# Two decay levels in one score product, an fp32r gate product, and key heads in steps of four halves

### Which function is being tuned?

```python
u = rmsnorm(h, g_mix)
z = u @ w_in                     # hq, hf, hi, hg | gq, gk, gv, gr, ga (ga: 16 columns)
# GLA heads: causal short conv and silu on gq, gk, gv; decay factor from a product of rank 16
log_alpha = log_sigmoid(ga @ w_gla_gate + b_gla_gate) / 16
# both groups, with b the running sum of the log decay, for every head
scores[t, s] = sum_c q[t, c] * k[s, c] * exp(b[t, c] - b[s, c])      # s <= t
out = scores @ v + (q * exp(b)) @ state
# per-head norm, gate; then
h += concat(out_hgrn2, out_gla) @ w_out
h += relu(rmsnorm(h) @ w_up)**2 @ w_down
h += sigmoid(rmsnorm(h) @ w_pg) * (p @ w_pp)
return rmsnorm(h)
```

### Which lines change?

- Two levels share one product: the keys of level 2r and of 2r+1 stand side by side as 128 columns, the queries too, and one 128x128 product per head gives both levels in its two diagonal quarters. A group of heads has three such products and the diagonal one, in place of six and one. Two `copy_predicated` of 64 partitions place them. The last 64 tokens' values are copied to the other half of the partitions (`values_twice`), since `A` now has scores in both.
- The level work of the third group moves from GpSimd to VectorE.
- The decay product (`alpha`) takes fp32r operands; high and low parts of the 16 rows lie in different partition groups, so that one product of K = 128 gives the sum of all. ScalarE and VectorE make the parts.
- The GLA key heads follow one another every four halves rather than three; the first tap and the bias of a key head move from VectorE to ScalarE.
- The sum of squares is folded to 512 columns on VectorE, so that one ones-product is left of four.
- The take-overs of the four PSUM banks wait for a signal of each bank, not for the whole half.

```diff
@@ -63,7 +62,8 @@
 N_COLS = C_CONV + CONV * 16
 
 K_IDENT, K_ONES, K_FOLD, K_MASK = 0, P, 2 * P, 2 * P + OWN
-N_CONST = K_MASK + (LEVELS + 1) * OWN
+LEVEL_PAIRS = LEVELS // 2
+N_CONST = K_MASK + (LEVEL_PAIRS + 1) * OWN
 
 
...
@@ -94,10 +94,11 @@
 GATE_STEPS = ((2, 3, 4, 5, 6),) * 3 + ((2, 4, 5, 7, 8),)
 
 
-VALUE_STEPS = (2, 4, 6, 3, 5, 8, 10)
+KEY_SPACE = 4
+VALUE_STEPS = (2, 4, 6, 3, 5, 8, 11)
 HG_STEPS = (VALUE_STEPS, (2, 5, 8, 4, 7, 9, 11))
 HG_SPACE = (3, 2)
-FOLD_AT = {1: H_PAIR[2] + 5, 2: H_PAIR[3] + 5, 3: H_PAIR[4] + 5, 4: H_PAIR[5] + 6, 5: H_PAIR[6] + 3, 6: H_OUT + 3}
+FOLD_AT = {1: H_PAIR[2] + 4, 2: H_PAIR[3] + 5, 3: H_PAIR[4] + 5, 4: H_PAIR[5] + 6, 5: H_PAIR[6] + 3, 6: H_OUT + 3}
 RING = 6
 SCRATCH = 256
...
@@ -299,6 +307,10 @@
 
         b7, b6 = BANK7.index, BANK6.index
 
+        def bank_value(p, j):
+
+            return (bank_done, 3 * p + j + 1) if j < 3 else (half_done, H_PAIR[p] + (16 if p else 15))
+
         def col(c):
             return cols[:, c:c + 1]
 
@@ -325,6 +337,34 @@
 
         def zt(j, first=0, n=S):
             return z[:, j, PAD + first:PAD + first + n]
+
+        def level_subs(engine, G, r):
+
+            if r == 0:
+                for i in range(2):
+                    engine.wait_ge(hk_dve[i] if G else gk_dve[i], 12 * G if G else 16)
+            if r or G:
+                engine.wait_ge(lv_made, 2 * (LEVEL_PAIRS * G + r))
+            for e in range(2):
+                half = 1 << (2 * r + e)
+                b = flat(b_own[:, :, :]).rearrange("q (n c) -> q n c", c=2 * half)
+                last = engine.tensor_tensor(
+                    flat(decay[:, e, :, :]).rearrange("q (n c) -> q n c", c=2 * half), b,
+                    b[:, :, half - 1:half].broadcast_to([P, 4 * OWN // (2 * half), 2 * half]), ALU.subtract)
+            last.then_inc(lv_made, 1)
+
+        def level_products(engine, G, r):
+
+            engine.wait_ge(lv_exp, LEVEL_PAIRS * G + r + 1)
+            if r == 0 and G:
+                engine.wait_ge(b7_free, b7(f"fold{G + 2}") + 1)
+                engine.wait_ge(b6_full, b6(f"scores{G - 1}.{LEVEL_PAIRS}") + 1)
+            elif r:
+                engine.wait_ge(b6_full, b6(f"scores{G}.{r}") + 1)
+            for out, own in ((kl, k_own[:, :, OWN:]), (ql, q_own[:, G % 2, :, :])):
+                last = engine.tensor_tensor(out.rearrange("q h (e t) -> q e h t", e=2),
+                                            own.unsqueeze(1).broadcast_to([P, 2, 4, OWN]), decay[:, :, :, :], ALU.mult)
+            last.then_inc(lv_made, 1)
 
         def gate_add(engine, c):
 
...
@@ -562,10 +569,10 @@
 
             for j in range(GLA_HEADS):
                 gla_keys(j)
-            for G in range(len(LEVELS_AT)):
-                for lv in range(LEVELS):
-                    level_sub(G, lv)
-                    level_products(G, lv)
+            for G in range(2):
+                for r in range(LEVEL_PAIRS):
+                    level_subs(pool, G, r)
+                    level_products(pool, G, r)
             for c in range(PG_GROUPS - 1):
                 gate_add(pool, c)
                 pool.tensor_tensor(group(sq, c), group(h, c), group(h, c), ALU.mult).then_inc(g_sq, 1)
...
@@ -658,6 +675,11 @@
                 s, n = j % 2, j // 2
                 act.wait_ge(gk_dve[s], 8 * n + 5)
                 act.activation(t[:, s, 2, :], t[:, s, 2, :], ACT.Exp).then_inc(gk_act[s], 1)
+                act.wait_ge(b6_full, b6(f"alpha{j}") + 1)
+                act.activation(t[:, s, 3, :], ps[:, 6, :], ACT.Identity, bias=col(C_BG + j)).then_inc(b6_free, 1)
+
+            def gla_decay(j):
+                s, n = j % 2, j // 2
                 act.wait_ge(b6_free, b6(f"alpha{j}") + 1)
                 soft(t[:, s, 1, :], t[:, s, 3, :], gk_act[s], 8 * n + 4)
 
...
@@ -728,13 +750,15 @@
                 act.wait_ge(gate_dve, 3 * n + 1)
                 act.activation(gate_e[:, :, :], gate_e[:, :, :], ACT.Exp).then_inc(gate_act, 1)
 
-            def level_exp(G, lv):
-                half = 1 << lv
+            def level_exp(G, r):
                 scale = 1.0 / GATE_NORM if G == 0 else 1.0
-                d = flat(decay[:, :, :]).rearrange("q (n c) -> q n c", c=2 * half)
-                act.wait_ge(lv_pool, 2 * (LEVELS * G + lv) + 1)
-                act.activation(d[:, :, 0:half], d[:, :, 0:half], ACT.Exp, scale=-scale)
-                act.activation(d[:, :, half:], d[:, :, half:], ACT.Exp, scale=scale).then_inc(lv_exp, 1)
+                act.wait_ge(lv_made, 2 * (LEVEL_PAIRS * G + r) + 1)
+                for e in range(2):
+                    half = 1 << (2 * r + e)
+                    d = flat(decay[:, e, :, :]).rearrange("q (n c) -> q n c", c=2 * half)
+                    act.activation(d[:, :, 0:half], d[:, :, 0:half], ACT.Exp, scale=-scale)
+                    last = act.activation(d[:, :, half:], d[:, :, half:], ACT.Exp, scale=scale)
+                last.then_inc(lv_exp, 1)
 
             def query_exp(G):
                 for i in range(2):
...
@@ -783,6 +807,13 @@
                 if p >= 2 and i == 0:
                     own_copy(p - 1)
                 if p == 1:
+                    if i == 3:
+                        act.wait_ge(code_evac, 1)
+                        act.activation(code_r, code[:, :], ACT.Copy).then_inc(code_hi, 1)
+                if p == 0 and i == 9:
+                    act.wait_ge(wa_landed, 16)
+                    act.activation(w_alpha_r, w_alpha[:, :], ACT.Copy).then_inc(wa_hi, 1)
+                if p == 1:
                     if i == 0:
                         ln_exp(rs_u[:, :], t[:, 0, 0, :], b7_free, b7("stat") + 1, rs_act, 0)
                         gq_copy()
...
@@ -1044,12 +1083,12 @@
                 v.wait_ge(rs_dve, 4)
                 v.wait_ge(init_pool, 1)
                 for j in range(4):
-                    v.wait_ge(half_done, H_PAIR[p] + (16 if p else 15))
+                    v.wait_ge(*bank_value(p, j))
                     v.tensor_tensor(zt(j), ps[:, j, :], rs_u[:, :], ALU.mult).then_inc(z_evac, 1)
 
-            def conv(j, c, dst, src, n, step, count):
...
@@ -1059,19 +1098,13 @@
 
             def gla_key1(j):
                 s, n = j % 2, 8 * (j // 2)
-                v.wait_ge(z_evac, j + 1)
-                if n:
-                    v.wait_ge(gk_dve[s], n)
-                    v.wait_ge(gk_pool[s], 2 * (j // 2))
-                conv(j, 4 + j, t[:, s, 0, :], lambda i: z[:, j, i:i + S], S, gk_dve[s], n)
+                conv(j, 4 + j, t[:, s, 0, :], lambda i: z[:, j, i:i + S], S, gk_dve[s], n, first=1)
 
             def gla_key2(j):
                 s, n = j % 2, j // 2
                 v.wait_ge(gk_act[s], 8 * n + 3)
                 v.scalar_tensor_tensor(t[:, s, 2, :], t[:, s, 0, :], 0.0, t[:, s, 1, :], ALU.min, ALU.subtract)\
                     .then_inc(gk_dve[s], 1)
-                v.wait_ge(b6_full, b6(f"alpha{j}") + 1)
-                v.tensor_scalar(t[:, s, 3, :], ps[:, 6, :], col(C_BG + j), None, ALU.add).then_inc(b6_free, 1)
 
             def scans(n, j, src, dst, step):
 
...
@@ -1168,6 +1201,19 @@
                 v.wait_ge(half_done, H_CODE + 2)
                 v.tensor_tensor(code[:, :], ps[:, 6, :], rs_u[:, :], ALU.mult).then_inc(code_evac, 1)
 
+            def alpha_weights_lo():
+
+                v.wait_ge(wa_hi, 1)
+                for row in (0, 4 * RANK):
+                    w = slice(row, row + 2 * RANK)
+                    v.tensor_tensor(w_alpha_r[w, :], w_alpha[w, :], w_alpha_r[w, :].bitcast(F32), ALU.subtract)\
+                        .then_inc(wa_lo, 1)
+
+            def alpha_code_lo():
+                v.wait_ge(code_hi, 1)
+                v.tensor_tensor(code_r[0:4 * RANK, :], code[0:4 * RANK, :], code_r[0:4 * RANK, :].bitcast(F32),
+                                ALU.subtract).then_inc(code_lo, 1)
+
             def gq_add():
                 v.wait_ge(gq_act, 2)
                 for i in range(2):
...
@@ -1238,10 +1284,20 @@
                 v.wait_ge(b6_free, m)
                 if n == 0 and G:
                     v.wait_ge(b6_full, b6(f"out{G}") + 1)
-                lv = n - 1 if n else LEVELS
-                mask = const[:, K_MASK + lv * OWN:K_MASK + (lv + 1) * OWN].bitcast(I32)
-                v.copy_predicated(A[:, :, :], over_heads(mask), by_head(ps[:, scores_bank(G, n), 0:4 * OWN]))\
-                    .then_inc(b6_free, 1)
+                mask = const[:, K_MASK + (n or 4) * OWN - OWN:K_MASK + (n or 4) * OWN].bitcast(I32)
+                scores_out = ps[:, scores_bank(G, n), :]
+                for e in range(0 if n else 1, 2):
+                    w = slice(e * OWN, (e + 1) * OWN)
+                    out = scores_out[w, :].rearrange("q (h c) -> q h c", c=P)[:, :, w] if n else \
+                        scores_out[w, 0:4 * OWN].rearrange("q (h c) -> q h c", c=OWN)
+                    last = v.copy_predicated(A[w, :, :], mask[w, :].unsqueeze(1).broadcast_to([OWN, 4, OWN]), out)
+                last.then_inc(b6_free, 1)
+
```

(85 more changed lines are left out.)

97 lines of the change are left out of this document (45 added, 52 removed).

### What does the profiler show before the change?

One profiled execution on the slowest core, in us unless ns is written; L12 is line 12 of the kernel. 1 busy time (PEld: TensorE's weight loads), 2 busy tenths in 40 slices (PEclk: granted clock), 3 DMA queues, 4 the chain that ended last, 5 costly groups with the idle time before them and its releaser, 6 DMA issues.

```text
span 934.9 us, 12754 instructions; the slowest of 8 cores (928.8 to 934.9 us)
## 1 busy us (share of the span) xinstructions
PE 840.7 (90%) x3784; PEld 631.2 (68%) x3784; DVE 724.2 (77%) x844; ACT 604.0 (65%) x773; POOL 85.7 (9%) x92
## 2 busy tenths in 40 slices
PE   9999999999999999999788899998999777777784
PEld 6888778888878888887766565656566445444552
DVE  4757988866766645577599999999998777777895
ACT  6634665635556543575477888898986666666683
POOL 0000232400000033003300000000000000000033
PEclk9999999999999999999999999999999999999998
DMA  8945434434443433499999999999999999999980
GB/s 272 331 144 180 136 135 136 148 125 147 136 167 109 162 136 135 137 309 327 342 335 340 332 340 342 339 335 339 340 338 338 340 338 336 346 337 338 341 280 25
DMA packets 34259, 236.31 MB, mean 253 GB/s; under 512 B 3824, under 2 KB 4080, under 8 KB 6160
## 3 DMA queue, kind: packets, MB, share of 16 engines
q1 hardware_dynamic: 34048, 234.98, 74.8%
q10 hardware_dynamic: 144, 0.52, 0.2%
HBM read 234.96 MB, written 0.52 MB: 252 GB/s over the span
## 4 chain that ended last, share of the span: by engine, by line
PE 46%; DVE 12%; DMA 12%; SPq 10%; issue 10%; ACT 6%; POOL 1%; DVEq 0%; ACTq 0%; POOLq 0%
SPq L498 10%; DVE lo L982 8%; DMA raw<-in_w_down 7%; PE ps L1579 7%; PE ps L1581 6%; PE ps L1580 6%; ACT w_hi L596 4%; DMA raw<-in_w_pg 4%; PE ps L1574 3%; PE ps L1576 3%; PE ps L1575 3%; PE ps L1565 2%; PE ps L1566 2%; PE ps L1752 2%; PE ps L1786 2%
## 5 line engine op out<-in xcount | busy, mean ns | idle before, releaser
L982 DVE TENSOR_TENSOR lo<-raw,w_hi 128x1024 fp32r<-128x1024 f32 x433 | 521.7, 1243 | 124.9 <-ACT w_hi L596 122.7
L596 ACT ACTIVATE w_hi<-raw 128x1024 fp32r<-128x1024 f32 x435 | 443.0, 1052 | 119.7 <-DMA raw<-in_w_down 47.1
L1786 PE MATMUL ps<-w_hi,a_stat 128*128 128x512 f32 x256 | 109.6, 428 | 40.9 <-DVE lo L982 40.9
L1579 PE MATMUL ps<-u,w_hi 128*128 128x512 f32 x320 | 128.0, 400 | 3.9 <-DVE lo L982 3.5
L1581 PE MATMUL ps<-u,lo 128*128 128x512 f32 x320 | 125.5, 392 | 0.0
L1580 PE MATMUL ps<-u,w_hi 128*128 128x512 f32 x320 | 125.4, 392 | 0.0
L1752 PE MATMUL ps<-w_hi,x_stat 128*128 128x512 f32 x256 | 110.4, 431 | 13.7 <-DVE lo L982 11.8
L1786 PEld LDWEIGHTS ps<-w_hi,a_stat 128*128 128x128 f32 x256 | 47.9, 187 | 89.8 <-issue 83.8
L1753 PE MATMUL ps<-lo,x_stat 128*128 128x512 f32 x256 | 102.1, 399 | 0.0
L1787 PE MATMUL ps<-lo,a_stat 128*128 128x512 f32 x256 | 100.6, 393 | 0.0
L1752 PEld LDWEIGHTS ps<-w_hi,x_stat 128*128 128x128 f32 x256 | 49.0, 192 | 58.4 <-issue 51.7
(11 more groups left out here) (222 smaller groups left out, 1023.7 us busy)
## 6 DMA issues: line engine op xcount, KB each, us to landing
raw<-in_w_up SPq DMA_DIRECT2D x64, 1024.0 KB, 18.8
raw<-in_w_down SPq DMA_DIRECT2D x64, 1024.0 KB, 33.3
raw<-in_w_in SPq DMA_DIRECT2D x54, 1024.0 KB, 5.9
raw<-in_w_out SPq DMA_DIRECT2D x16, 1024.0 KB, 12.5
raw<-in_w_pg SPq DMA_DIRECT2D x15, 1024.0 KB, 33.8
raw<-in_xT SPq DMA_DIRECT2D x3, 1024.0 KB, 17.7
raw<-in_w_pp SPq DMA_DIRECT2D x2, 1024.0 KB, 29.0
raw<-in_xT SPq DMA_DIRECT2D x4, 256.0 KB, 6.4
```

Of the source, the lines that this page charges most:

```text
L596: act.activation(w_hi[:, hf % STAGES, :], raw_half(hf), ACT.Copy).then_inc(w_hi_ready, 1)
L982: v.tensor_tensor(lo_half(hf), raw, hi.bitcast(F32), ALU.subtract).then_inc(w_lo_ready, 1)
L1579: pe.matmul(out, hi[:, w], u[:, k, 0, :], start=first, stop=False)
L1786: pe.matmul(ps[:, bank, :], stat[:, k + i, :], hi[:, w], start=k + i == first, stop=False)
```

### How long did it take before?

| | before |
|---|---|
| median of the runs | 934.86 us |
| the profiled execution | 936.62 us |
| its span, slowest core (core 0) | 934.9 us |
| span of all cores | 928.8 to 934.9 us |
| TensorE matmul busy | 840.7 us (90%), 3784 instructions |
| VectorE busy | 724.2 us (77%) |
| ScalarE busy | 604.0 us (65%) |
| GpSimd busy | 85.7 us (9%) |
| bytes moved | 236.31 MB, mean 253 GB/s |

### What was predicted before the run?

TensorE was taken to bound the kernel to about 400 us, full DMA from about 440; savings of 5.9, 2.5 and 2.8 us, together 11.2, less a stall of about 1, net 10, gave 924.5 us, range 916 to 933.

### Did it help?

The edit saved 1.3% of the run time.

The changed kernel takes 923.87 us (median), the kernel before 934.86; the ratio is 0.987, with a 95% interval of 0.9844 to 0.9897. In a second set of runs the same two kernels took 926.20 and 934.83 us, ratio 0.9904 (0.9883 to 0.9924). The forecast was 924.5 us. In some executions, whatever the kernel, the cores of one die run slow; the first two medians count these in (without them they are 923.45 and 934.78 us), and no other time in this document does. So the change brings 8.6 to 11.3 us, 0.9 to 1.2%.

What follows compares the result with a forecast made beforehand.

Steps and rivals of the forecast that it cites:

- The two stages: Whole kernel: TensorE sets the pace up to about 400 us; from about 440 us DMA runs full at 339 GB/s.
- What lies behind is absorbed: Behind about 400 us: TensorE time saved there is absorbed by the full DMA stream; only savings ahead move the end.
- The sum: Ahead of about 400 us: TensorE savings of 5.9, 2.5 and 2.8 us, together 11.2; net 10 us after a stall.
- a stall: At the decay product: it now waits for a VectorE, a ScalarE and a second VectorE step, about 1 us lost.
- Statistic: Input statistic, ahead of about 400 us: eight records become two, 2.8 us less.
- Level products: Score products ahead of 400 us: six of twelve groups vanish, the others stay about as dear, 5.9 us less.
- Decay products: Four decay products ahead of about 400 us: from 4.1 us to single fp32r ones near 0.4 each, 2.5 us less.
- The strongest way to the other side: Moved VectorE work meets an engine 96.14 of 100 us busy at 600 to 700 us; buffers late, stream stalls: 942 us.

### Why the prediction came out right, and where its sum was wrong

The measured cause: the input projection, where TensorE's stream of halves sets the pace, became 9.5 us shorter (w_code transfer to first w_out transfer 357.0 to 347.5 us on the median core), because TensorE has 10.1 us less to do there (354.2 to 344.1 us) and waits only 0.6 us longer (2.8 to 3.4 us). The end came earlier by about as much: 934.86 to 923.87 us in one set of runs, 934.83 to 926.20 in another.

*The two stages.* The forecast said that TensorE paces the kernel up to the first w_out transfer near 400 us and that a full DMA stream runs from there to the end, so that time saved ahead of it moves the end one for one. That held. Four edits that lengthened the input projection by 2.7, 3.5, 4.3 and 6.4 us gave 928.67, 929.67, 929.76 and 932.66 us, against 926.20 for the changed kernel: 2.5, 3.5, 3.6 and 6.5 us more. (The Trainium skill, "Perfetto Trace Analysis", section "Optimization Strategy", says that kernels can have several regimes with a different most-contended engine in each; the windows agree, TensorE 38.8 to 40.0 us busy of 40 between 40 and 400 us and the DMA share at 1.00 from 480 us to 800.)

*What lies behind is absorbed.* Right for what was taken away, wrong for what might be added. With the third group's products cut to a quarter the kernel gained at most about 1 us, and with its level work back on GpSimd nothing changed (926.33 against 926.20 us). But with six more groups of products there it took 932.65 us, 6.5 more: between 440 and 480 us the stream has little reserve, as each w_up transfer waits for a w_out half to free its buffer, and on the slowest core the DMA fell to 268 GB/s, against 305 and 317 in the two profiles of the changed kernel. The forecast read "the DMA is full" as "there is slack".

*The sum.* It was put at 5.9 us for the level products, 2.5 for the decay products and 2.8 for the statistic, 11.2 in all, less 1 for a stall: 10 us net. Measured are 10.1 us of work less 0.6 of waiting, 9.5. The mechanism is the one forecast, and one term was too large; that the waiting came out small is in part luck, as it hangs on two parts of the change that the sum didn't have.

- Statistic: 2.8 forecast; 2.6 us of work, and 2.7 us of the stretch when its four products alone were put back. Right. Yet up to the second pair the changed kernel gains only 1.4 us, as TensorE now waits 0.9 us for VectorE at the second half of `w_code`. The change made that subtraction wider (0.28 to 0.68 us) and put the statistic one half later; which of the two it is was not tried. The forecast had neither.
- Level products: 5.9 forecast, 4.9 us measured. This term was mis-sized. It took 1.04 us for a group of four from the busy time, in which the matmuls overlap; from its start to the next matmul a group takes 0.81 to 0.87 us, with 64 columns and with 128. Issuing the six remaining groups ahead of 400 us twice cost 4.3 us.
- Decay products: 2.5 forecast less 1 for a stall. This is the step that failed. The plain fp32 product takes 0.88 us in the stream and the fp32r one 0.23, as forecast, but with plain products put back (and the wider subtraction for `w_code` left in) TensorE had only 1.4 us more work, waited 2.0 us less (1.4 against 3.4 us), and the projection was 0.65 us *shorter* still. Time off TensorE was counted in full where TensorE then waits for the low halves that VectorE makes. (What ties those waits to the steps that make the fp32r parts wasn't tried by itself.)
- Not in the sum: the wider spacing of the key heads. With three halves again TensorE's idle time went from 3.4 to 7.9 us, the projection took 6.4 us more and the kernel 932.66 us, nearly the time before. The spacing is no gain of 6.4 us on the kernel before, which waits only 2.8 us with three halves: it keeps down waits that other parts of the change bring, since with three halves the changed kernel is 3.8 us *behind* the kernel before at 161 us, with less work. Likely these are the steps that moved to ScalarE (VectorE waits 17.9 us for ScalarE's high halves there, 8.6 with four halves); that was not tried by itself, nor was the kernel before with four halves. A row that could have warned was there: a low half that TensorE waited 1.61 us for, in the middle of the key heads.
- Not in the sum: the signal of each bank. Without it the projection took 3.5 us more, 2.0 of it idle time. It lets VectorE and ScalarE empty bank 0 while TensorE still fills banks 1 to 3, and the next pair waits less. Without it the changed kernel falls behind the kernel before at those places (0.9 us in the fourth pair, 1.2 in the fifth), so this too mostly makes up for waits that the change brings.

The parts undone one by one add up to 2.7 + 4.3 - 0.65 + 6.4 + 3.5 = 16.3 us, against 9.5 us for all. They interact: two of them are worth what they are only beside the others. By place in the kernel the gain is 1.4 us up to the second pair, 4.2 while the key heads and the first group's levels run, 1.1 in the stretch behind where no product went away, and 2.8 in the second group's levels.

*The strongest way to the other side*, VectorE's extra work in the third group and a stalled stream, at 942 us, did not happen, though the work came to 6.7 us (six subtractions of 0.42 us and six products of 0.69), near the 6 forecast. A mean core lost 1.5 us of the full stream there, against 0.6 with this work on GpSimd, and the time did not show it. What stalls the stream is TensorE work added there.

*The size.* Of the 11.0 us between the first medians 9.5 are the projection; the rest is not the change's: from the first w_out transfer to the end the median core took 537.5 us before, 533.7 and 538.6 in two profiles of the changed kernel.

### What carries over to other kernels?

Where a stage is paced by one engine that waits now and then for others, split it into that engine's work and its idle time, before and after. Shortening the work pays only as far as the others keep up, so put the side work's spacing and the hand-over signals into the forecast: here they won nothing by themselves that the runs show, but to take them back cost 6.4 and 3.5 us. Price a small product by the distance to the next matmul's start, not by its busy time. Find the one transfer that ends the paced stage and measure to it: it gave 0.1 us where the total gave 1 or 2. A DMA at full rate is not a reserve; look at what frees the buffers before calling added work there free.

### What did the runs show of the hardware?

- A plain fp32 product of 128x512 takes 0.88 us in TensorE's stream (two records), the same in fp32r 0.23 us. For small products the width hardly counts: four fp32 products of 64 columns and four of 128 both take 0.81 to 0.87 us from their start to that of the next matmul, where the means of one record were 274 and 309 ns.
- TensorE's granted clock falls in the third group and comes back. In 440 to 450 us it is 0.67 to 0.71 on the eight cores of the changed kernel and 0.83 to 1.00 on those of the kernel before, which gets to 0.50 to 0.94 in 450 to 460 us; 0.50 is the level of 1.2 GHz, 1.00 that of 2.4, and what lies between is a mix. Ahead of the fall TensorE of the changed kernel was 40.00 us busy of 40 in every window from 200 to 400 us and 34.96 in 400 to 440. With six groups more in the third head group two cores kept 0.71 to 0.82 from 450 to 600 us, and their spans, both 930.2 us, were within 1.1 us of the next two: TensorE's clock there did not set the end.
